# The norm's weight row in PSUM for the last stage, and output tiles over three pairs of banks

**Trace summary.** One profiled execution on the slowest core, in us unless ns is written; L12 is line 12 of the kernel. 1 busy time (PEld: TensorE's weight loads), 2 busy tenths in 40 slices (PEclk: granted clock), 3 DMA queues, 4 the chain that ended last, 5 costly groups with the idle time before them and its releaser, 6 DMA issues.

```text
span 842.9 us, 18224 instructions; the slowest of 8 cores (838.1 to 842.9 us)
## 1 busy us (share of the span) xinstructions
PE 791.3 (94%) x5646; PEld 474.8 (56%) x5716; DVE 483.4 (57%) x917; ACT 429.6 (51%) x734; POOL 411.1 (49%) x430
## 2 busy tenths in 40 slices
PE   3988999999999999999999999989999999999991
PEld 0556656657666657656656656545555555554440
DVE  2445667677677768678768678632122112215998
ACT  1546567567567567577557567333111111114674
POOL 5233675672766673676663676461221222112554
PEclk9999999999999999999999999999999999999996
DMA  9947485534555635435731336852517221011763
GB/s 122 162 80 105 62 158 114 120 95 102 112 128 114 138 77 107 114 96 120 164 69 63 91 89 120 174 140 75 100 30 122 51 51 51 1 51 51 258 226 147
DMA packets 51964, 89.49 MB, mean 106 GB/s; under 512 B 29296, under 2 KB 34432, under 8 KB 50720
## 3 DMA queue, kind: packets, MB, share of 16 engines
q1 hardware_dynamic: 41872, 58.88, 25.3%
q0 software_dynamic: 10000, 29.45, 22.6%
HBM read 85.18 MB, written 26.28 MB: 132 GB/s over the span
## 4 chain that ended last, share of the span: by engine, by line
PE 83%; issue 4%; ACT 4%; DVE 4%; DMA 3%; POOL 1%; DVEq 0%; ACTq 0%; SPq 0%; POOLq 0%
PE PS L708 31%; PE PS L881 25%; PE PS L721 11%; PE PS L943 2%; DVE xtp L1469 2%; DMA wu<-wp 2%; PE PS L773 2%; PE PS L776 2%; PE PS L734 1%; ACT scr L1192 1%; PE PS L809 1%; DMA S<-s 1%; ACT g L989 1%; ACT xn L1205 1%; PE PS L811 1%
## 5 line engine op out<-in xcount | busy, mean ns | idle before, releaser
L708 PE MATMUL PS<-xT,wu 128*128 128x512 bf16 x908 | 214.8, 381 | 5.7 <-DMA wu<-wp 2.8
L708 PEld LDWEIGHTS PS<-xT,wu 128*128 128x128 bf16 x944 | 89.0, 98 | 96.0 <-issue 6.8
L465 POOL TENSOR_TENSOR mT<-m,thb 128x413 bf16<-128x413 f32 (+1 forms) x40 | 42.2, 1056 | 161.1 <-DVE thb L1436 161.1
L881 PE MATMUL PS<-xT,wu 128*128 128x413 bf16 (+1 forms) x640 | 118.9, 338 | 0.6 <-DVE so L1400 0.6
L881 PE MATMUL PS<-onT,wu 128*128 128x413 bf16 (+1 forms) x640 | 118.8, 338 | 0.0
L1430 DVE SCALAR_TENSOR_TENSOR m<-tha,PS 128x413 f32<-128x413 bf16 (+1 forms) x40 | 23.4, 585 | 135.4 <-PE PS L881 130.5
L536 POOL CAST S0b<-S 128x1024 bf16<-128x1024 f32 x32 | 34.2, 1067 | 126.4 <-DVE S L1392 66.2
L721 PE MATMUL PS<-wu,xT 128*128 128x256 bf16 x768 | 90.4, 274 | 3.1 <-ACT g L996 2.5
L881 PEld LDWEIGHTS PS<-xT,wu 128*128 128x128 bf16 x640 | 62.3, 98 | 49.8 <-issue 0.8
L881 PEld LDWEIGHTS PS<-onT,wu 128*128 128x128 bf16 x640 | 62.2, 98 | 48.8
L1160 ACT ACTIVATE tha<-PS 128x413 bf16<-128x413 f32 (+1 forms) x40 | 20.7, 516 | 134.6 <-PE PS L881 134.6
(11 more groups left out here) (158 smaller groups left out, 1271.1 us busy)
## 6 DMA issues: line engine op xcount, KB each, us to landing
S<-s SPq DMA_DIRECT2D x32, 512.0 KB, 6.4
s<-S SPq DMA_DIRECT2D x32, 512.0 KB, 4.1
wu<-wp POOLq DMA_DIRECT2D x20, 512.0 KB, 10.5
wu<-fw POOLq DMA_DIRECT2D x8, 1024.0 KB, 10.3
xtp<-xtok SPq DMA_DIRECT2D x16, 512.0 KB, 4.2
y<-xn SPq DMA_DIRECT2D x16, 512.0 KB, 2.9
onT<-wp POOLq DMA_DIRECT2D x7, 512.0 KB, 14.2
xT<-xb POOLq DMA_DIRECT2D x3, 1024.0 KB, 14.6
```

The lines of the kernel that those rows point to most:

```text
L465: e.tensor_tensor(mT[:, dc, t0:t0 + n], m1[k % 2][:, 0:n], thb[k % 2][:, 0:n], op=ALU.add).then_inc(mt_pool.s, mt_pool.up(k))
L708: mm = e.matmul(bank[:], lhsT=wslot(st.p, piece)[:, col:col + 128], rhs=xT[:, c, X0 + st.t0:X0 + st.t0 + BLK], start=(c == 0), stop=(c == 7))
L881: mm = e.matmul(bank[:, 0:n], lhsT=wu[:, 2 * (dc % 3) + q // 2, w0:w0 + 128], rhs=rhs, start=(c == 0), stop=(c == 7))
```

**Old kernel.**

| what | us |
|---|---|
| median of 3 runs | 844.79 |
| the profiled execution's own time | 844.89 |
| its span, slowest core (core 4) | 842.9 |
| spans of the eight cores | 838.1 to 842.9 |
| TensorE busy over the span | 791.3 (94%) |
| VectorE busy over the span | 483.4 (57%) |
| first matmul of the last stage | 765.29 |
| ScalarE for one tile, from the start of its square to the end of the scaling behind it | 802.08 to 805.19 |
| VectorE's starts of L1469 for five tiles in turn | 796.96, 800.45, 805.20, 808.69, 813.44 |
| VectorE's last two instructions, L1490 | 838.11 to 840.57 |

**Computes.**

```python
merged = jax.nn.sigmoid(mg_a) * p_a + jax.nn.sigmoid(mg_b) * p_b
y = jnp.einsum('btd,de->bte', merged, w_out)

z = (DEEPNORM_ALPHA * x + y).astype(f32)
mu = jnp.mean(z, axis=-1, keepdims=True)
zc = z - mu
var = jnp.mean(zc * zc, axis=-1, keepdims=True)
out = zc * lax.rsqrt(var + NORM_EPS) * ln_g.astype(f32) + ln_b.astype(f32)
```

**Modification.** Behind item 25 of the merge VectorE copies lng (128 x 1024 f32) from SBUF into banks 6 and 7. In the last stage the multiply reads it there. The output tiles rotate over the three pairs of banks 0 to 5, beginning with the pair whose merge results are oldest, so a tile waits for the reader of the tile three before it instead of four.

```diff
--- before.py
+++ after.py
@@ -245,7 +245,7 @@
     v_dve, scan_dve, ke_dve = sig("v_dve"), sig("scan_dve"), sig("ke_dve")
     qe_dve, s_dve, xs_dve = sig("qe_dve"), sig("s_dve"), sig("xs_dve")
     s0_dve, so_dve, son_dve = sig("s0_dve"), sig("so_dve"), sig("son_dve")
-    mrg_dve, z_dve, ln_dve = sig("mrg_dve"), sig("z_dve"), sig("ln_dve")
+    mrg_dve, z_dve, ln_dve, lng_dve = sig("mrg_dve"), sig("z_dve"), sig("ln_dve"), sig("lng_dve")
 
     ebl_pool, qe_pool, conv_pool = sig("ebl_pool"), sig("qe_pool"), sig("conv_pool")
     on_pool, s0b_pool, fin_pool = sig("on_pool"), sig("s0b_pool"), sig("fin_pool")
@@ -926,21 +926,24 @@
     def pe_final(e):
         e.wait_ge(ld_wo.s, ld_wo.at())
         n0 = len(ring)
+        first = (n0 % RING + 1) // 2 % 3
         for ti in range(ntile):
+            pair = (first + ti) % 3
+            bank_of["o", ti] = PS[:, 2 * pair:2 * pair + 2, :]
             r0 = ti * 128
             m = min(128, TT - r0)
             e.wait_ge(mt_pool.s, mt_pool.at(items.index((7, (r0 + m - 1) // 413 if m == 128 else 4))))
 
             if ti < 3:
                 for n in range(n0 - RING, n0):
-                    if n % RING // 2 == ti:
+                    if n % RING // 2 == pair:
                         before, before_tag = ring[n]
                         e.wait_ge(before.s, before.at(*before_tag))
-            elif ti >= 4:
-                e.wait_ge(z_dve.s, z_dve.at(ti - 4))
+            else:
+                e.wait_ge(z_dve.s, z_dve.at(ti - 3))
             for hh in range(2):
                 for c in range(8):
-                    mm = e.matmul(PS[0:m, 2 * (ti % 4) + hh, :], lhsT=mT[:, c, r0:r0 + m],
+                    mm = e.matmul(PS[0:m, 2 * pair + hh, :], lhsT=mT[:, c, r0:r0 + m],
                                   rhs=wo[:, c, hh * 512:(hh + 1) * 512], start=(c == 0), stop=(c == 7))
             mm.then_inc(f2_done.s, f2_done.up(ti))
 
@@ -1455,10 +1458,14 @@
             elif k == 6:
                 dve_sample_on(e, 3, 1)
                 dve_sample_on(e, 3, 0)
+            elif k == 25:
+                e.wait_ge(ld_lng.s, ld_lng.at())
+                e.tensor_copy(PS[:, RING:RING + 2, :], lng[:].rearrange("p (a t) -> p a t", t=512)).then_inc(
+                    lng_dve.s, lng_dve.up())
 
     def dve_final(e):
-        e.wait_ge(ld_lng.s, ld_lng.at())
         e.wait_ge(ld_lnb.s, ld_lnb.at())
+        e.wait_ge(lng_dve.s, lng_dve.at())
         for ti in range(ntile):
             m = min(128, TT - ti * 128)
             x, f = xt[ti % NXT], fst[ti % 4]
@@ -1467,7 +1474,7 @@
             if ti >= 4:
                 e.wait_ge(norm_act.s, norm_act.at(ti - 4, "x"))
             e.scalar_tensor_tensor(x[0:m, :].rearrange("p (a t) -> p a t", t=512),
-                                   PS[0:m, 2 * (ti % 4):2 * (ti % 4) + 2, :], 0.5 / ALPHA,
+                                   bank_of["o", ti][0:m, :, :], 0.5 / ALPHA,
                                    x[0:m, :].rearrange("p (a t) -> p a t", t=512), op0=ALU.mult,
                                    op1=ALU.add, accum_out=f[0:m, 0:1]).then_inc(z_dve.s, z_dve.up(ti))
             e.wait_ge(z_dve.s, z_dve.at(ti))
@@ -1476,8 +1483,9 @@
             if ti >= NXN:
                 e.wait_ge(st_y[ti % NXN].s, st_y[ti % NXN].at(ti - NXN))
             e.wait_ge(ln_dve.s, ln_dve.at(ti, "mean"))
-            e.scalar_tensor_tensor(xn[ti % NXN][0:m, :], x[0:m, :], f[0:m, 1:2], lng[0:m, :], op0=ALU.add,
-                                   op1=ALU.mult).then_inc(ln_dve.s, ln_dve.up(ti, "g"))
+            e.scalar_tensor_tensor(xn[ti % NXN][0:m, :].rearrange("p (a t) -> p a t", t=512),
+                                   x[0:m, :].rearrange("p (a t) -> p a t", t=512), f[0:m, 1:2],
+                                   PS[0:m, RING:RING + 2, :], op0=ALU.add, op1=ALU.mult).then_inc(ln_dve.s, ln_dve.up(ti, "g"))
             if ti == ntile - 1:
                 dve_last(e, ntile - 2)
         dve_last(e, ntile - 1)
```

**After the run.** The edit saved 1.3% of the run time.

The changed kernel takes 834.5 us, the median of 4 runs (833.63 to 836.47); the kernel before, run beside it, 845.52 (844.47 to 846.57, 4 runs). The ratio is 0.9873, with a 95% interval of 0.9849 to 0.9897. Beside the experiments the kernel before took 844.38 us; there one or two runs of every kernel were disturbed, up to 981 us, which the medians count in and the ratios leave out.

The account below looks back on a forecast made before the run. The prediction took VectorE, held up by GpSimd's add, to bound the last stage, with TensorE setting the pace afterwards. Savings of 9.3, 1.0 and 1.0, together 11.3 us, gave 833.5 us, range 831.5 to 838.5.

Parts of the forecast that it names:

- Two SBUF operands wait for GpSimd, one SBUF and one PSUM operand don't: Last stage, VectorE's multiply by the weight row: with the row in PSUM about 1.3 us in every tile, before 3.23 and 1.97.
- main risk: Last stage: a PSUM second input is blocked by GpSimd too, every tile takes 4.75 us, about 853 us; slower given 0.04.
- VectorE then needs about 3.0 us a tile, ScalarE 3.11, and TensorE sets the pace at 3.46: Last stage: with the multiply freed, TensorE limits, its 17 tiles taking 58.7 us.
- Three pairs suffice: Last stage's PSUM banks: a pair is read 1.3 us after it is full and wanted again about 5 us later.
- The copy falls where VectorE has room: Merge: VectorE's new copy of the weight row into PSUM takes 1 to 2 us, where VectorE has room.
- The last tile's start moves by 9.3 us: End of last stage: the last tile's first VectorE op moves from 833.39 to 824.1 us, 9.3 saved.
- Taking the oldest banks first saves 1.0 us: Start of last stage: the order removes most of the 1.1 us for which TensorE waited, 1.0 saved.
- Behind the last tile 1.0 us: End of kernel: VectorE's work of 7.2 us becomes about 6 without the blocked 3.2 us multiply, 1.0 saved.

**Why the prediction was right.**

The prediction was 833.5 us in a range of 831.5 to 838.5; measured were 834.5, or 11.0 us saved where it said 11.3. The main cause is the place of one operand: VectorE's multiply by the norm's weight row took two operands from SBUF and stood still whenever GpSimd's add was already running. With the row in PSUM it no longer does, and VectorE stops being the slowest engine of the stage. With the multiply alone put back to SBUF the kernel took 843.72 us, beside 844.38 for the kernel before, and the stretch behind the merge was 10.2 us longer than in the changed kernel. With GpSimd's add left out of the kernel before instead, it took 834.39 us, though both operands of the multiply were still in SBUF.

- *Two SBUF operands wait for GpSimd, one SBUF and one PSUM operand don't; the multiply will take about 1.3 us.* Right: 1.28 us beside a running add, against 3.23 and 1.97 in turn. The second input in PSUM is as free as the first, which the prediction named as its main risk. The Trainium skill, page "SBUF — State Buffer", section "Who interferes with whom", says that a VectorE instruction with two SBUF inputs contends with a GpSimd instruction that reads SBUF, and that one with at most one SBUF input, outside the two-port modes, does not. The traces agree: 1.28 us with one, 3.23 and 1.97 with two.
- *VectorE then needs about 3.0 us a tile, ScalarE 3.11, and TensorE sets the pace at 3.46.* Right, read from the trace: a tile every 3.45 us, TensorE in one piece for 58.75 us. VectorE waits 0.57 us for TensorE in each tile, so it needs 2.88, and ScalarE waits 0.35 us for VectorE, so it needs 3.10. No run made TensorE faster to see what comes next.
- *Three pairs suffice.* Right: TensorE had no gap in the changed kernel. With the row back in SBUF it had two, 2.3 us in all, while VectorE was the limit and nothing hung on them: its matmuls ended 6.7 us before VectorE started the last tile.
- *The copy falls where VectorE has room.* Right: it took 1.22 us at 689.2, deep in the merge, and TensorE was busy for all of the 118 us from 640 to 758 on each of the eight cores, in the kernel before as in the changed one.
- *The last tile's start moves by 9.3 us.* Counted from TensorE's first output matmul it was 833.39 - 765.29 = 68.10 us and is 825.97 - 767.04 = 58.93, 9.2 less.
- *Taking the oldest banks first saves 1.0 us.* Right, 1.1: with the order alone turned back TensorE's wait of 0.90 to 1.12 us ahead of the stage returned, and the stage was 1.1 us longer on all eight cores. The difference is too small for the intervals of the whole times (834.92 us with the order turned back, 0.9882 of the kernel before against 0.9873).
- *Behind the last tile 1.0 us, as VectorE would work about 6 us there instead of 7.2.* The number is right, in part by luck. From the last tile's first VectorE instruction to the end of the span it was 842.9 - 833.39 = 9.51 us and is 834.5 - 825.97 = 8.53, 1.0 less. The multiply there went from 3.22 to 1.27 us, but part of this was given back: the closing scale-and-bias instructions, two SBUF operands each, now start at 828.75 while GpSimd's last add runs from 827.30 to 829.65, and the first of them takes 1.99 us where it took 1.27. Another 0.25 us went between VectorE's last instruction and the end of the span, 2.58 us where it was 2.33. VectorE's work there was 828.75 + 3.17 - 825.97 = 5.95 us, as forecast, but the prediction gave no reason for its 6: taking the block out of the 3.22 us multiply leaves 7.18 - 1.95 = 5.23, and it did not name the closing instruction that would be blocked in its place.

The terms sum to 9.2 + 1.1 + 1.0 = 11.3 us, which is the difference between the middles of the eight cores' stages. The 0.3 us that the medians save less lies within the runs' spread.

**What to carry to other kernels.**

Where VectorE and GpSimd work side by side, look on the timeline for a VectorE instruction with two SBUF inputs whose duration changes from tile to tile and whose end keeps a fixed distance from the end of GpSimd's: it is waiting, not working. One operand moved to PSUM frees it, if banks can be spared. Count first what the next engine needs per tile, for the gain ends there; here that was 3.46 us out of 4.12, and nearly all of it was had as well when half of the multiplies stayed in SBUF (a stage of 67.75 to 67.90 us against 67.43 to 67.53). A wait of 2.0 us then came only in every sixth tile, and VectorE has 0.57 us to spare in each.

**What the runs showed of the hardware.**

- The exclusion goes both ways, and in these traces the first to start wins. With the weight row read from SBUF for the odd tiles alone, GpSimd's add started 0.48 and 0.18 us behind a running multiply and took 3.04 and 3.32 us instead of 2.36, while the multiply kept its 1.28. With the bias add left out, even GpSimd's copy of one element took 1.14 us instead of 0.17 when it started 0.18 us behind such a multiply. The Trainium skill, page "SBUF — State Buffer", section "SBUF: two separate sides", calls it an exclusive lock that goes to whoever starts first, for the whole instruction; the traces agree.
- Because of this the cost depends on the phase between the engines: the same multiply from SBUF was blocked in 15 of 17 tiles in the kernel before, where all tiles used it (mean 2437 ns), and in three of eight when every other tile did (mean 2028 ns, and the stage only 0.3 to 0.4 us longer than with none).
- The program ahead of the merge's end is all but the same in every kernel here, yet its last matmul ends at 757.46 us on one core of one profiled execution and at 766.99 on another. The stretch behind it repeats to 0.2 us over the eight cores of each profile. A change of 1 us in a late stage is to be read from the stage, on all cores, and not from the span of the slowest.
